# Gate products of an encoder kernel: two passes of the rounded format, with one set of one-hot rows made by ScalarE

## The chip, the cores and the metric

The kernel runs on one core of a Trainium2 chip. The metric is the device time of one execution in microseconds (us); several executions are timed and the median is given. TensorE (PE in the rows), VectorE (DVE), ScalarE (ACT), GpSimd (POOL) and the queues that issue transfers (SP and POOL) run side by side and wait for one another on semaphores.

## The reference, cut to what matters

One encoder layer over 768 tokens of width 1024: RMSNorm, an input projection, neighbourhood attention and retention, an output projection, and a product-key expert mixer (PEER). The mixer is what the change touches:

```python
gates = softmax(best_s)                  # 8 heads x 16 chosen experts = 128 per token
def block(xt, e, g):
    ue = u[e]
    a = gelu(einsum('td,tkd->tk', xt, ue))
    ve = v[e]
    return einsum('tk,tkd->td', g * a, ve)
```

There are 128 x 128 = 16384 experts; an expert is a pair (i, j) of key numbers.

## The kernel before, in words

The 768 tokens are six tiles of 128. Three of them (0 to 2, "sparse") fetch their chosen rows of `v` by indirect transfers and add them on VectorE ("visits": a `scalar_tensor_tensor` of 1024 columns each). The other three (3 to 5, `DENSE`) are computed against all experts. For these the kernel needs a dense table of gates: for each token t a 128 x 128 matrix G(j, i), which holds the gate of expert (i, j) where it was chosen and 0 elsewhere.

The expert loop has 256 **steps**. Steps 0 to 127 are for tiles 0 and 1, steps 128 to 255 for tiles 2 to 5. In a step SP loads 128 rows of `u` into `raw` (512 KB); ScalarE rounds them into `sp_hi` (`u_hi`, L691); the rest `raw - sp_hi` goes into `sp_lo` (by POOL up to step 183, L469, and by VectorE from step 184, L1583); TensorE makes 24 products of the rounded format `float32r` (`exact`, L805: hi x hi, hi x lo, lo x hi for 8 slices of the width) into one PSUM bank; ScalarE applies gelu (L699) and SP stores the result. In the second half `raw` has two slots, so the load of step s+2 waits for the split of step s, and PSUM has two banks, so step s waits for the gelu of step s-2.

The **gates** are made inside the same loop, in three windows of 16 steps (`GATES_AT`: steps 184 to 199 for tile 3, 209 to 224 for tile 4, 234 to 249 for tile 5). In a step of a window two groups of four tokens are done. For a group, VectorE writes two sets of one-hot rows for the 128 choices k of each token: `hot_b[k, j]` is 1 where j is the second key of choice k (one instruction, L1497), and `hot_a[k, i]` is the gate where i is the first key of choice k (four instructions, L1501). TensorE multiplies them for each of the four tokens (`gates`, L1051, plain float32, 128 x 128 x 128), and ScalarE copies the four products out of PSUM into `stage` (L765). TensorE does group one, half of the step's 24 products, group two, the other half. VectorE makes the rows of step s+1 during step s, after the split of step s+1: rows of group one, one visit, rows of group two, the other visits. The buffers hold four groups (`HOT`).

The transposed key numbers and gates come from `turned_choice` (L1485) into `idx_t`, once for each of the three tiles, before the first window. After the windows of tiles 3 and 4, SP stores `stage` to memory in eight parts of 1 MB (`store_part`, L366), one a step. After step 255 a third phase multiplies the gated activations with `v`; its first two loads of `v` (`load_v`, 512 KB each) are issued in step 232.

## Time and profile before

| what | value |
|---|---|
| median of 3 runs | 2527.94 us (2519.12 to 2534.35) |
| the profiled execution | 2519.59 us, of it 2517.8 us between the first and the last instruction |
| TensorE busy | 2389.7 us (95%), granted clock 0.975 in the mean |
| VectorE, ScalarE, GpSimd busy | 1828.6 us (73%), 927.4 us (37%), 1332.9 us (53%) |
| steps 128 to 255 | about 1139 to 1963 us of the span |
| the three windows | about 1445.7 to 1562.6, 1622 to 1744.9, 1808 to 1930.9 us |

Busy shares are means over the whole span; what a change in a window is worth is read from the window. The clock is given as a share of 2.4 GHz (1.00), the lower level being 0.50 (1.2 GHz). A matrix product in plain float32 stands in the trace as two passes (so a group of four tokens is "x8"), one in the rounded format as one; both are named f32 in the rows.

### The profile page before, as it was taken

Reading aid. Unit: us, or ns where it says so; the run is one execution under the profiler, and the core shown is the slowest. Engines: PE = TensorE matmul, PEld = TensorE weight load, DVE = VectorE, ACT = ScalarE, POOL = GpSimd, SP = SyncE. Lnnn points to the kernel's source line nnn. Section 1 sums busy time; section 2 is a strip of 40 time slices with the busy share of each in tenths; the row PEclk is TensorE's granted clock in tenths of the full one; section 3 lists DMA queues with packets and bytes.
Section 4 is the critical chain, followed back from the end, with each engine's and each line's share of the span. In section 5 each row is a group of like instructions: output and inputs, shape, how many; then the busy total and the mean of one; then the engine's idle time right before and its main releaser. Section 6 shows DMA issues by size and latency. Waiting matters only on the chain.

```text
span 2517.8 us, 34594 instructions
## 1 busy us (share of the span) xinstructions
PE 2389.7 (95%) x12777; PEld 2033.9 (81%) x12777; DVE 1828.6 (73%) x3571; ACT 927.4 (37%) x1426; POOL 1332.9 (53%) x892
## 2 busy tenths in 40 slices
PE   7988999999999898899999999899799999999997
PEld 7868999999866667788888888687688788878786
DVE  4673796454378788659897298597597688888886
ACT  4443444654333322333333333233233333333333
POOL 0000698000466674564444367588586388888860
PEclk9987999999999899999999999999999999999999
DMA  5433677877766665573444478978978899999994
GB/s 166 156 130 123 206 223 221 262 218 229 241 199 213 196 219 201 198 254 117 139 150 138 149 244 259 349 237 261 362 243 275 315 332 344 347 348 347 341 369 161
DMA packets 252679, 596.84 MB, mean 237 GB/s; under 512 B 35792, under 2 KB 118224, under 8 KB 251872
## 3 DMA queue, kind: packets, MB, share of 16 engines
q1 hardware_dynamic: 182496, 385.69, 45.8%
q0 software_dynamic: 67712, 201.61, 23.9%
q10 hardware_dynamic: 2304, 7.34, 0.9%
q8 instruction: 102, 1.67, 0.3%
q14 instruction: 65, 0.53, 0.1%
HBM read 521.12 MB, written 73.40 MB: 236 GB/s over the span
## 4 chain that ended last, share of the span: by engine, by line
PE 35%; POOL 17%; issue 4%; DMA 4%; DVE 4%; ACT 2%; SPq 1%; DVEq 0%; ACTq 0%
PE ps L805 28%; POOL a_got L478 9%; POOL picked L473 8%; PE ps L835 3%; DMA raw<-in_experts 3%; PE ps L1051 2%; DMA picked<-in_experts,vidx 1%; SPq L358 1%; DVE acc L1534 1%; DVE acc_odd L1534 1%; PE ps L1024 1%; POOL sp_lo L469 0%; PE ps L851 0%; ACT sp_hi L691 0%; DVE att L1317 0%
## 5 line engine op out<-in xcount | busy, mean ns | idle before, releaser
L473 POOL DMA_INDIRECT picked<-in_experts,vidx x384 | 517.7, 1348 | 542.6 <-PE ps L805 219.4
L805 PE MATMUL ps<-ht_hi,sp_hi 128*128 128x256 f32 (+1 forms) x2048 | 701.4, 342 | 17.4 <-DVE sp_lo L1583 14.4
L805 PE MATMUL ps<-ht_lo,sp_hi 128*128 128x256 f32 (+1 forms) x2048 | 690.4, 337 | 0.0
L805 PE MATMUL ps<-ht_hi,sp_lo 128*128 128x256 f32 (+1 forms) x2048 | 689.7, 337 | 0.0
L478 POOL DMA_INDIRECT a_got<-acts,aidx x384 | 514.9, 1341 | 127.5 <-issue 116.1
L469 POOL TENSOR_TENSOR sp_lo<-raw,sp_hi 128x1024 fp32r<-128x1024 f32 x112 | 296.9, 2666 | 453.0 <-ACT sp_hi L691 453.0
L805 PEld LDWEIGHTS ps<-ht_hi,sp_hi 128*128 128x128 f32 x2048 | 390.1, 190 | 61.4 <-DVE sp_lo L1583 19.1
L805 PEld LDWEIGHTS ps<-ht_hi,sp_lo 128*128 128x128 f32 x2048 | 389.5, 190 | 40.7
L805 PEld LDWEIGHTS ps<-ht_lo,sp_hi 128*128 128x128 f32 x2048 | 390.2, 191 | 36.4
L1583 DVE TENSOR_TENSOR sp_lo<-raw,sp_hi 128x1024 fp32r<-128x1024 f32 x144 | 176.3, 1224 | 223.1 <-ACT sp_hi L691 222.8
L699 ACT ACTIVATE act_g<-ps 128x256 f32<-128x256 f32 (+1 forms) x256 | 125.8, 491 | 527.2 <-PE ps L805 525.3
L805 PE MATMUL ps<-v_hi,w_hi 128*128 128x512 f32 x768 | 302.5, 394 | 9.0 <-DVE v_lo L1574 4.7
L691 ACT ACTIVATE sp_hi<-raw 128x1024 fp32r<-128x1024 f32 x256 | 269.3, 1054 | 89.5 <-DMA raw<-in_experts 89.4
L805 PE MATMUL ps<-v_hi,w_lo 128*128 128x512 f32 x768 | 300.0, 391 | 0.0
L805 PE MATMUL ps<-v_lo,w_hi 128*128 128x512 f32 x768 | 300.0, 391 | 0.0
L1534 DVE SCALAR_TENSOR_TENSOR acc<-picked,wts,acc 128x1024 f32<-128x1024 f32 x192 | 245.4, 1278 | 26.1 <-DMA picked<-in_experts,vidx 25.7
L709 ACT ACTIVATE v_hi<-v_raw 128x1024 fp32r<-128x1024 f32 x128 | 135.8, 1061 | 340.9 <-PE ps L805 335.7
L1534 DVE SCALAR_TENSOR_TENSOR acc_odd<-picked,wts,acc_odd 128x1024 f32<-128x1024 f32 x189 | 241.7, 1279 | 19.8 <-DMA picked<-in_experts,vidx 19.8
L1115 DVE TENSOR_TENSOR sp_lo<-raw,sp_hi 128x1024 fp32r<-128x1024 f32 x104 | 126.8, 1223 | 160.8 <-ACT sp_hi L530 148.2
L1574 DVE TENSOR_TENSOR v_lo<-v_raw,v_hi 128x1024 fp32r<-128x1024 f32 x128 | 156.6, 1223 | 74.4 <-ACT v_hi L709 74.3
L805 PEld LDWEIGHTS ps<-v_hi,w_hi 128*128 128x128 f32 x768 | 144.8, 188 | 48.6 <-issue 11.5
L805 PEld LDWEIGHTS ps<-v_hi,w_lo 128*128 128x128 f32 x768 | 144.8, 189 | 30.5
(187 smaller groups left out, 3608.2 us busy)
## 6 DMA issues: line engine op xcount, KB each, us to landing
raw<-in_experts SPq DMA_DIRECT2D x256, 512.0 KB, 3.9
v_raw<-in_experts SPq DMA_DIRECT2D x128, 512.0 KB, 5.9
raw<-in_front SPq DMA_DIRECT2D x104, 512.0 KB, 3.7
acts<-act_g SPq DMA_DIRECT2D x128, 256.0 KB, 3.3
act_in<-acts SPq DMA_DIRECT2D x128, 192.0 KB, 5.9
acts<-act_g SPq DMA_DIRECT2D x128, 128.0 KB, 2.2
gates<-stage SPq DMA_DIRECT2D x16, 1024.0 KB, 11.4
g_in<-gates SPq DMA_DIRECT2D x128, 128.0 KB, 5.9
```

Source lines behind the costliest of these rows:

```text
L469: pool.tensor_tensor(sp_lo[:, k], raw[:, k], sp_hi[:, k].bitcast(F32), ALU.subtract).then_inc(S["u_lo"], 1)
L473: pool.indirect_dma_start(picked[n % SLOTS][:, :], None, v_rows, bass.IndirectOffsetOnAxis(ap=vidx[:, n // P, n % P:n % P + 1], axis=0)).t ...
L478: pool.indirect_dma_start(a_got[:, n // P, n % P:n % P + 1], None, acts[n // P // 2], bass.IndirectOffsetOnAxis(ap=aidx[:, n // P, n % P:n ...
L691: act.activation(sp_hi[:, k], raw[:, k], ACT.Copy).then_inc(S["u_hi"], 1)
L699: act.activation(act_g[q][:, step % 2], ps[:, step % 2, 0:TILES[q] * P], ACT.Gelu_apprx_tanh).then_inc(S["gelu_done"], 1)
L709: act.activation(v_hi[r % 3][:, :], v_raw[:, r % RING], ACT.Copy).then_inc(S["v_hi"], 1)
L805: last = pe.matmul(out, l, r, start=start and k == 0, stop=stop and k == 2, skip_group_check=True)
L835: last = pe.matmul(ps[:, n % 2, 0:w], lhs, x, start=e == 0, stop=e == 23, skip_group_check=True)
L1115: dve.tensor_tensor(sp_lo[:, k], raw[:, k], sp_hi[:, k].bitcast(F32), ALU.subtract).then_inc(S["lo_ready"], 1)
L1534: last = dve.scalar_tensor_tensor(o[:, :], row, w, o[:, :], ALU.mult, ALU.add)
L1574: dve.tensor_tensor(v_lo[r % 3][:, :], v_raw[:, r % RING], v_hi[r % 3][:, :].bitcast(F32), ALU.subtract).then_inc(S["v_lo"], 1)
L1583: dve.tensor_tensor(sp_lo[:, k], raw[:, k], sp_hi[:, k].bitcast(F32), ALU.subtract).then_inc(S["u_lo_dve"], 1)
```

## The change

The gate is split as the other operands are: a rounded part and a remainder. The products of a token become two of the rounded format that add up in PSUM: `hot_b` with `hot_a` (gate's rounded part) and `hot_b` with `hot_lo` (its remainder). VectorE now writes `hot_lo` with the instruction that wrote `hot_a`. ScalarE writes `hot_a`, in two instructions for each token: the distance |i - key| (Abs, its bias read from `idx_t`), then Relu(gate - gate x distance), its scale and its bias read from `idx_t` and `gate_hi`; between the four Abs and the four Relu of a group it waits for its own writes. `turned_choice` makes four tables in place of three. `hot_lo` takes the place of two `v` buffers, so the first two loads of `v` wait for the last gate product and move from step 232 to step 251; some other buffers get new addresses.

```diff
-        idx_t = sb("idx_t", A0 + 16 * KB, [P, 3, SPARSE, P])
-        hot_a = sb("hot_a", A0, [P, HOT, 4, P])
-        hot_b = sb("hot_b", A0 + 8 * KB, [P, HOT, 4, P])
+        idx_t = sb("idx_t", A0 + 16 * KB, [P, 4, SPARSE, P])
+        gate_hi = sb("gate_hi", A0 + 22 * KB, [P, SPARSE, P], F32R)
+        hot_a = sb("hot_a", A0, [P, HOT, 4, P], F32R)
+        hot_lo = sb("hot_lo", A0 + 32 * KB, [P, HOT, 4, P], F32R)
+        hot_b = sb("hot_b", A0 + 8 * KB, [P, HOT, 4, P], F32R)
...
-                if step == STEPS - 24:
-                    sp.wait_ge(S["tk_chosen"], NT)
+                if step == STEPS - 5:
+                    sp.wait_ge(S["gate_mm"], 32 * SPARSE)
                     for r in range(2):
                         load_v(r)
...
+            def hot_rows(t, g):
+
+                n = 32 * (t - SPARSE) + g
+                if n >= HOT:
+                    act.wait_ge(S["gate_mm"], n - HOT + 1)
+                act.wait_ge(S["idx_ready"], t - SPARSE + 1)
+                for k in range(4):
+                    tok = 4 * g + k
+                    last = act.activation(hot_a[:, g % HOT, k, :], s["iota"][:, :], ACT.Abs, scale=-1.0,
+                                          bias=idx_t[:, 0, t - SPARSE, tok:tok + 1])
+                last.then_inc(S["hot_dist"], 1)
+                act.wait_ge(S["hot_dist"], n + 1)
+                for k in range(4):
+                    tok = 4 * g + k
+                    last = act.activation(hot_a[:, g % HOT, k, :], hot_a[:, g % HOT, k, :].bitcast(F32), ACT.Relu,
+                                          scale=idx_t[:, 2, t - SPARSE, tok:tok + 1],
+                                          bias=gate_hi[:, t - SPARSE, tok:tok + 1].bitcast(F32))
+                last.then_inc(S["hot_a_ready"], 1)
...
             for step in range(N_KEYS, STEPS):
                 exponents(step)
+                window = gate_window(step + 1)
+                if window:
+                    for g in range(2):
+                        hot_rows(window[0], window[1] + g)
                 window = gate_window(step)
...
                 pe.wait_ge(S["hot_ready"], n + 1)
+                pe.wait_ge(S["hot_a_ready"], n + 1)
...
                 for k in range(4):
-                    last = pe.matmul(ps[:, 2 + g % HOT, tile_cols(k)], hot_b[:, g % HOT, k, :], hot_a[:, g % HOT, k, :],
-                                     start=True, stop=True, skip_group_check=True)
+                    pe.matmul(ps[:, 2 + g % HOT, tile_cols(k)], hot_b[:, g % HOT, k, :], hot_a[:, g % HOT, k, :],
+                              start=True, stop=False, skip_group_check=True)
+                    last = pe.matmul(ps[:, 2 + g % HOT, tile_cols(k)], hot_b[:, g % HOT, k, :], hot_lo[:, g % HOT, k, :],
+                                     start=False, stop=True, skip_group_check=True)
...
-                dve.tensor_copy(idx_t[:, :, t - SPARSE, :], ps[:, 6, 0:3 * P].rearrange("p (c n) -> p c n", c=3)
-                                ).then_inc(S["idx_ready"], 1)
+                dve.tensor_copy(idx_t[:, 0:2, t - SPARSE, :], ps[:, 6, 0:2 * P].rearrange("p (c n) -> p c n", c=2))
+                steps.add(dve.tensor_copy(gate_hi[:, t - SPARSE, :], ps[:, 6, 2 * P:3 * P]))
+                steps.settle()
+                dve.tensor_scalar(idx_t[:, 2, t - SPARSE, :], gate_hi[:, t - SPARSE, :].bitcast(F32), -1.0, None,
+                                  ALU.mult)
+                dve.tensor_tensor(idx_t[:, 3, t - SPARSE, :], ps[:, 6, 2 * P:3 * P],
+                                  gate_hi[:, t - SPARSE, :].bitcast(F32), ALU.subtract).then_inc(S["idx_ready"], 1)
...
-                    last = dve.tensor_scalar(hot_a[:, g % HOT, q, :], s["iota"][:, :], idx_t[:, 0, t - SPARSE, tok:tok + 1],
-                                             idx_t[:, 2, t - SPARSE, tok:tok + 1], ALU.is_equal, ALU.mult)
+                    last = dve.tensor_scalar(hot_lo[:, g % HOT, q, :], s["iota"][:, :], idx_t[:, 0, t - SPARSE, tok:tok + 1],
+                                             idx_t[:, 3, t - SPARSE, tok:tok + 1], ALU.is_equal, ALU.mult)
```

On ScalarE, the order of instructions of the kernel before, from the gelu of step 183 to the rounding that follows step 184 (`act_g` is gelu's output, `sp_hi` the rounded `u`, `stage` the copy of the gate products):

```order
L699 ACTIVATE act_g_109<-ps 128x512
L691 ACTIVATE sp_hi<-raw 128x1024
L765 ACTIVATE stage<-ps 128x128x4 x2
L699 ACTIVATE act_g_109<-ps 128x512
L691 ACTIVATE sp_hi<-raw 128x1024
```

The same place on ScalarE in the changed kernel (its line numbers are the changed kernel's: L702 is gelu, L694 the rounding, L791 the copy; L713 is the Abs, L719 the Relu):

```order
L702 ACTIVATE act_g_109<-ps 128x512
L694 ACTIVATE sp_hi<-raw 128x1024
L713 ACTIVATE hot_a<-iota,idx_t 128x128 x4
L719 ACTIVATE hot_a<-hot_a,gate_hi,idx_t 128x128 x4
L713 ACTIVATE hot_a<-iota,idx_t 128x128 x4
L719 ACTIVATE hot_a<-hot_a,gate_hi,idx_t 128x128 x4
L791 ACTIVATE stage<-ps 128x128x4 x2
L702 ACTIVATE act_g_109<-ps 128x512
L694 ACTIVATE sp_hi<-raw 128x1024
```

Sixteen instructions of 128 columns (the rows for the next step) now stand ahead of the copies, the gelu and the rounding of a step, in 48 steps. No table load is added: the whole program has 29 before and after.

On TensorE, the first gate group of step 184 and what stands around it, before:

```order
L805 MATMUL ps<-ht_lo_52,sp_hi 128x512
L805 MATMUL ps<-ht_hi_50,sp_lo 128x512
L1051 MATMUL ps<-hot_a,hot_b 128x128 x4
L805 MATMUL ps<-ht_hi_50,sp_hi 128x512
L805 MATMUL ps<-ht_lo_52,sp_hi 128x512
```

The same place on TensorE in the changed kernel (L831 is the line of `exact`):

```order
L831 MATMUL ps<-ht_hi_50,sp_lo 128x512
L1078 MATMUL ps<-hot_a,hot_b 128x128
L1080 MATMUL ps<-hot_lo,hot_b 128x128
L1078 MATMUL ps<-hot_a,hot_b 128x128
L1080 MATMUL ps<-hot_lo,hot_b 128x128
L1078 MATMUL ps<-hot_a,hot_b 128x128
L1080 MATMUL ps<-hot_lo,hot_b 128x128
L1078 MATMUL ps<-hot_a,hot_b 128x128
L1080 MATMUL ps<-hot_lo,hot_b 128x128
L831 MATMUL ps<-ht_hi_50,sp_hi 128x512
```

Four products became eight, at the same place in the step.

## Rows read from the trace of the kernel before

**Rows 1.** Busy time by stage: steps before the windows, window one, a store stage.
```profile
core 0: us, PE busy (x) PEld busy (x) DVE busy (x) ACT busy (x) POOL busy (x), PEclk, DMA share, GB/s
1140.00:1445.00 305.00, 304.74 (x1344) 250.73 (x1343) 228.96 (x766) 97.11 (x123) 140.65 (x55) 1.00 0.42 141
1445.70:1562.60 116.90, 116.90 (x645) 101.37 (x645) 107.61 (x203) 42.72 (x66) 82.09 (x62) 1.00 0.75 245
...
1744.90:1811.00 66.10, 55.16 (x232) 43.28 (x231) 31.85 (x36) 15.12 (x19) 38.73 (x35) 0.97 1.05 365
```
**Rows 2.** Timeline of ScalarE around the first window (start, length; idle before in brackets).
```profile
1440.49 0.60 ACT L699 ACTIVATE act_g<-ps 128x512 f32<-128x512 f32 x1 [3.89 <-PE ps L805]
...
1445.93 0.60 ACT L699 ACTIVATE act_g<-ps 128x512 f32<-128x512 f32 x1 [3.89 <-PE ps L805]
...
1453.19 0.60 ACT L699 ACTIVATE act_g<-ps 128x512 f32<-128x512 f32 x1 [2.14 <-PE ps L805]
1453.68 1.05 ACT L691 ACTIVATE sp_hi<-raw 128x1024 fp32r<-128x1024 f32 x1
1454.63 0.59 ACT L765 ACTIVATE stage<-ps 128x512 f32<-128x512 f32 x1
```
**Rows 3.** Timeline of TensorE in step 184: group one, a product, group two.
```profile
1445.74 1.05 PE L1051 MATMUL ps<-hot_a,hot_b 128*128 128x128 f32 x8
1446.55 0.48 PE L805 MATMUL ps<-ht_hi,sp_hi 128*128 128x512 f32 x1
...
1449.37 1.05 PE L1051 MATMUL ps<-hot_a,hot_b 128*128 128x128 f32 x8
```
**Rows 4.** Timeline of VectorE in the second window: one step from split to split.
```profile
1626.16 1.22 DVE L1583 TENSOR_TENSOR sp_lo<-raw,sp_hi 128x1024 fp32r<-128x1024 f32 x1
...
1627.89 1.11 DVE L1501 TENSOR_SCALAR hot_a<-iota,idx_t 128x128 f32<-128x128 f32 x4
...
1632.94 1.22 DVE L1583 TENSOR_TENSOR sp_lo<-raw,sp_hi 128x1024 fp32r<-128x1024 f32 x1
```
**Rows 5.** Waits in the windows and between: total, times, longest.
```profile
PE ps L1051 <- DVE hot_a L1501: 14.1, 6, 4.0
```
**Rows 6.** Timeline of TensorE: the first groups after these waits, windows two and three.
```profile
1622.20 2.07 PE L1051 MATMUL ps<-hot_a,hot_b 128*128 128x128 f32 x8 [3.57 <-DVE hot_a L1501]
...
1808.23 1.16 PE L1051 MATMUL ps<-hot_a,hot_b 128*128 128x128 f32 x8 [2.69 <-DVE hot_a L1501]
...
1819.77 1.77 PE L1051 MATMUL ps<-hot_a,hot_b 128*128 128x128 f32 x8 [3.98 <-DVE hot_a L1501]
```
**Rows 7.** TensorE's busy time and granted clock in a stretch of the first front.
```profile
core 0: us, PE busy (x), PEclk, DMA share, GB/s
201.70:217.00 15.30, 15.30 (x72) 0.50 0.11 35
```
**Rows 8.** Timeline of TensorE: rounded products of 128 columns, then of 256.
```profile
221.78 0.41 PE L851 MATMUL ps<-ht_lo,sp_hi 128*128 128x128 f32 x1
221.99 0.41 PE L851 MATMUL ps<-ht_hi,sp_lo 128*128 128x128 f32 x1
...
1046.64 0.28 PE L851 MATMUL ps<-ht_hi,sp_hi 128*128 128x256 f32 x1
1046.76 0.28 PE L851 MATMUL ps<-ht_lo,sp_hi 128*128 128x256 f32 x1
```
**Rows 9.** Timeline of ScalarE: own writes awaited; eight instructions with a pointer scale.
```profile
1018.45 0.18 ACT L543 ACTIVATION_READ_ACCUMULATOR junk<-x 128x1 f32 x1
1018.73 1.06 ACT L543 ACTIVATE junk<-x 128x1024 f32<-128x1024 f32 x1
...
1036.72 2.18 ACT L564 ACTIVATE ht_hi<-ps,g 128x128 fp32r<-128x128 f32 x8 [3.81 <-PE ps L817]
1038.74 1.11 ACT L530 ACTIVATE sp_hi<-raw 128x1024 fp32r<-128x1024 f32 x1
```
**Rows 10.** Groups by line and shape: exponentials that read a pointer bias from SBUF.
```profile
L610 ACT ACTIVATE na_p<-na_sc,nmx 128x512 f32<-128x512 f32 x32 | 23.1, 723 | 100.0 <-DVE nmx L1246 100.0
...
L610 ACT ACTIVATE na_p<-na_sc,nmx 128x256 f32<-128x256 f32 x16 | 8.2, 510 | 22.0 <-DVE nmx L1246 22.0
```
**Rows 11.** SP's queue: the first two loads of `v`, step 232.
```profile
1800.71 5.02 SPq L377 DMA_DIRECT2D v_raw<-in_experts  x2
```

More of the change, by code:

```diff
@@ L181, in encoder_program @@
                   for i, at in enumerate((0, 4 * KB, 8 * KB, 12 * KB, V0 + 19 * KB + 512))]
-        v_raw = sb("v_raw", A0 + 32 * KB, [P, RING, 1024])
+        v_raw = [sb(f"v_raw{k}", A0 + at * KB, [P, 1024]) for k, at in enumerate((32, 36, 44, 28))]
         v_hi = [sb(f"v_hi{k}", A0 + at * KB, [P, 1024], F32R) for k, at in enumerate((0, 4, 48))]
         v_lo = [sb(f"v_lo{k}", A0 + at * KB, [P, 1024], F32R) for k, at in enumerate((8, 12, 60))]
-        act_in = [sb(f"act_in{k}", A0 + at * 512, [P, HALF]) for k, at in enumerate((42, 45, 112, 115))]
-        g_in = sb("g_in", A0 + 52 * KB, [P, RING, 2 * P])
+        act_in = [sb(f"act_in{k}", A0 + at * 512, [P, HALF]) for k, at in enumerate((104, 107, 112, 115))]
+        g_in = [sb(f"g_in{k}", at, [P, 2 * P])
+                for k, at in enumerate((W0 + 34 * KB, W0 + 35 * KB, A0 + 40 * KB, A0 + 41 * KB))]
         w_f = sb("w_f", 16 * KB, [P, 2, HALF])
@@ L210, in encoder_program @@
             "dve_step", "pool_step", "sc_done", "evac", "tk_first", "tk_second", "tk_diff", "tk_exp",
-            "tk_chosen", "idx_turned", "idx_ready", "hot_ready",
+            "tk_chosen", "idx_turned", "idx_ready", "hot_ready", "hot_dist", "hot_a_ready",
             "gate_mm", "gate_evac", "gate_out3", "gate_out4", "fg_in",
@@ L376, in load_v @@
             def load_v(r):
-                sp.dma_start(v_raw[:, r % RING, :], a["experts"][r, 1]).then_inc(v_in[r % RING], 16)
+                sp.dma_start(v_raw[r % RING][:, :], a["experts"][r, 1]).then_inc(v_in[r % RING], 16)
             def load_weights(r):
                 sp.dma_start(act_in[r % RING][:, :], acts_rows[1][r, :, P:]).then_inc(act_in_done[r % RING], 16)
-                sp.dma_start(g_in[:, r % RING, :], a["gates"][r, :, SPARSE * P:(NT - 1) * P]
+                sp.dma_start(g_in[r % RING][:, :], a["gates"][r, :, SPARSE * P:(NT - 1) * P]
                              ).then_inc(gate_in[r % RING], 16)
@@ L708, in v_part @@
                     act.wait_ge(S["y_done"], r - 2)
-                act.activation(v_hi[r % 3][:, :], v_raw[:, r % RING], ACT.Copy).then_inc(S["v_hi"], 1)
+                act.activation(v_hi[r % 3][:, :], v_raw[r % RING][:, :], ACT.Copy).then_inc(S["v_hi"], 1)
             def exponents(step):
@@ L1559, in weights @@
                 dve.tensor_tensor(w_f[:, r % 2, 2 * P:], act_in[r % RING][:, 2 * P:], stage[:, r, :], ALU.mult)
-                dve.tensor_tensor(w_f[:, r % 2, 0:2 * P], act_in[r % RING][:, 0:2 * P], g_in[:, r % RING], ALU.mult
+                dve.tensor_tensor(w_f[:, r % 2, 0:2 * P], act_in[r % RING][:, 0:2 * P], g_in[r % RING][:, :], ALU.mult
                                   ).then_inc(S["w_ready"], 1)
@@ L1573, in v_part @@
                     dve.wait_ge(S["a_done"], STEPS)
-                dve.tensor_tensor(v_lo[r % 3][:, :], v_raw[:, r % RING], v_hi[r % 3][:, :].bitcast(F32), ALU.subtract
+                dve.tensor_tensor(v_lo[r % 3][:, :], v_raw[r % RING][:, :], v_hi[r % 3][:, :].bitcast(F32), ALU.subtract
                                   ).then_inc(S["v_lo"], 1)
```

## Prediction

> **What bounds the kernel now.** I read first the busy time by stage, since the change touches one loop only. In window one TensorE is busy 116.90 of 116.90 us; VectorE follows with 107.61 and ScalarE has 42.72 [rows 1]. So there TensorE is the bound, VectorE is close behind it, and ScalarE is the idle engine to which the change gives work. The timelines give the step. A plain step lasts 5.44 us from gelu to gelu (1440.49 to 1445.93), a window step 7.26 (1445.93 to 1453.19), and in it ScalarE still waits 2.14 us for TensorE before a gelu [rows 2]. The difference is two gate groups of 0.91 each; on TensorE's own timeline a group's eight passes take 0.81 us until the next product starts, about 0.10 a pass, and the rest is the change of shape [rows 3]. VectorE goes from split to split in 6.78 us (1626.16 to 1632.94) [rows 4]. Then I read the waits: TensorE waits six times for the one-hot rows, 14.1 us together [rows 5]. The first waits of windows two and three, 3.57 and 2.69, come when a load of `u` was late; a third, 3.98, falls in step 235 [rows 6].
>
> **TensorE: what the rounded format costs.** Removed are 384 plain products, which are 768 passes of 128 columns; added are 768 rounded products of 128 columns. A group is eight passes before and after, so the question is one pass. The trace has rounded products of 128 columns only at half clock: at a granted 0.50 [rows 7] they start 0.21 us apart [rows 8], which halved for the full clock is 0.107. A rounded product of 256 columns starts 0.12 after the one ahead at full clock [rows 8]. So a pass costs between 0.107 and 0.12 where it cost about 0.10, and a group 0.91 to 1.01. I take 0.91: no gain, and a step of 7.25; the other end is a step of 7.45.
> The Trainium skill, TensorE: Matmul & The Clock Gate, section LDWEIGHTS (loading the stationary operand), says that a weight load takes its columns over 1.2 in ns whatever the other sizes, which speaks against the change: 107 ns for each of eight loads a group, before as after. By that rule the group is 0.85 plus the change of shape, the same 0.91, and the trace agrees with its 0.10 to 0.107.
>
> **ScalarE: sixteen instructions a step.** Their price is worked out from start to start.
> Without a pointer: gelu (512 columns from PSUM) to rounding 0.49, rounding (1024 from SBUF) to copy 0.95 [rows 2]. A column costs (723 - 510)/256 = 0.83 ns [rows 10], so the fixed part is 0.06 for PSUM and 0.10 for SBUF. With one pointer: eight of 128 columns from PSUM in 2.02 us (1036.72 to 1038.74) [rows 9], 0.253 each, less 0.107 of columns 0.146; so a pointer costs 0.08.
> Abs: 0.107 + 0.10 + 0.08 = 0.285. Relu has two pointers, which no row shows; the second costs between 0 and the 0.10 by which the exponential's fixed 0.297 [rows 10] exceeds the rounding's 0.20 (1.05 less 0.85 of columns [rows 2]). I take 0.08, the start-to-start price of the first: 0.365.
> The wait for its own writes: the fourth Abs must end, 0.107 + 0.297 = 0.404, and after an awaited end the next starts 0.10 later (1018.63 to 1018.73 [rows 9]).
> A group: 3 x 0.285 + 0.404 + 0.10 + 4 x 0.365 = 2.82; two 5.64. The old work of a step: 0.49 + 0.95 and two copies at 0.49, 2.42. Together **8.06 us a step against TensorE's 7.25**. Gelu, rounding and copies stand behind the new rows in one queue, so nothing lets ScalarE go faster than this sum.
>
> **How much of it reaches the end.** Take the end of TensorE's step 182 as 0. ScalarE does gelu and rounding until 1.44, the first group for 184 until 4.26, the second until 7.08; TensorE starts 184 at 5.44, unhindered. Gelu and rounding until 8.52, first group for 185 at 11.34; TensorE is free at 12.69, 1.35 to spare. The spare shrinks by 0.81 a step: 0.54 for step 186, a wait of 0.27 for 187, and 0.81 more in each of the 12 steps to 199: 10.0 us a window, 30.0 for three. Behind step 249 no rows are wanted and nothing more is lost.
> Given back: of the 14.1 us of waits the two that open windows two and three stay; the other 14.1 - 3.57 - 2.69 = 7.8 lie inside windows in which TensorE would wait for ScalarE anyhow, while VectorE, 1.3 us a step short of the new pace, catches up. The 3.98 of them also loses a cause: the two loads of `v`, 5.02 us in SP's queue in step 232 [rows 11], stood ahead of a load of `u` in a stage whose transfers are saturated (share 1.05, 365 GB/s [rows 1]).
> At their new place in step 251 the loads move 1 MB, which at 365 GB/s is 2.9 us if nothing hides it, 0 if a plain step's spare does; I take 1.
>
> At no cost: `hot_lo` has the instructions that `hot_a` had. If writing the rounded format slowed them, which no row shows, VectorE's 6.78 could grow by 1.28 a step, 0.16 on each of eight that start 0.28 apart (1.11 for four, overlapped [rows 4]), before it passed ScalarE. `turned_choice` gets three more small instructions and a wait for each of three tiles, at about 0.28 some 3 us; they lie ahead of window one, where VectorE is busy 229 of 305 us and TensorE does not wait [rows 1]. Without that cover they cost those 3 us. New addresses move no wait: what lay there is last used by work awaited earlier. TensorE's waits of at most 0.8 us between steps are shorter than those after which passes ran slower (2.07 for eight after 3.57 [rows 6]).
>
> **Sum.** 30.0 - 7.8 + 1 = +23.2 on the profiled execution's 2519.6: 2542.8. The median shown is 8.35 above that execution, and I carry this distance: **2551 us**.
>
> **Rivals.**
> *ScalarE keeps up, nothing gained or lost.* Where the second pointer is free, a step is 8.06 - 8 x 0.08 = 7.42, the spare (2.3 at step 185) shrinks by 0.17 a step and lasts the window. Only the `v` loads' 4 us come back: 2524; with TensorE at 7.45, 48 x 0.2 = 9.6 more, 2534. For it: no row has two pointers. Against: the first one shows its price start to start.
> *Faster.* A rounded pass of 128 columns could cost half of 256 columns at full clock, 0.06; a group would save 0.4 and TensorE's step fall to 6.4. This pays only where ScalarE is below 7.25, say at 0.253 for all sixteen: group 3 x 0.253 + 0.384 + 0.10 + 4 x 0.253 = 2.25, step 6.92 (VectorE's floor is 6.78). 48 x 0.33 + 4 = 20 faster: 2508. Against: at half clock 128 columns take 256 cycles' time (0.21 us at 1.2 GHz), not 128.
> *Much slower.* If the short instructions did not overlap at all, a group would be 4 x 0.404 + 0.10 + 4 x 0.50 = 3.7, a step 9.8, and three windows about 112 less the 6.8: 2633. Against: every row in a run starts about 0.1 before the end of the one ahead [rows 2, 9].
> *The dear pointers.* At 0.10 for each: Abs 0.305, Relu 0.405, group 3.04, step 8.50; 1.25 a step from step 186 on, some 17 a window: 51 - 6.8 = 44, 2572.
> The Trainium skill, ScalarE: Activation LUTs, section What ACT_TABLE_LOAD costs, gives 93 ns for each pointer operand and an overlap of 93 ns between neighbours. By it, as an estimate, Abs is 0.29, Relu 0.39 and the step 8.3, about 9 us over my sum; the rows' 0.08 and 0.10 lie around its price, and the two-pointer case no run here shows yet.
>
> **How the numbers follow.** ScalarE as the bound at about 8.06 (2537 to 2572 with its prices): 0.62. ScalarE keeps up (2520 to 2534): 0.22. Faster by the halved pass: 0.06. Slower than 2575 by missing overlap or a wait not seen here: 0.10. The range 2520 to 2575 leaves out the last two; the likeliest case's own range is 2537 to 2572. A measurement of this kernel tells about 0.5% from no change, 12.6 us: slower is the likeliest case without its lowest part and the last, 0.65; the same is the second case and that part, 0.28; faster 0.07.
>
> **What would show it.** Right: in the windows TensorE waits about 0.8 us a step for ScalarE's `hot_a`, from the third or fourth step on; ScalarE is busy without gaps and its gelus 8.1 apart; a group's eight passes keep 0.8 us; Relu starts 0.08 further apart than Abs. Wrong: gelus 7.25 apart with ScalarE waiting for TensorE (second pointer free), passes 0.06 apart (halved), TensorE waiting for `hot_lo` (VectorE slowed), or waits behind step 251 for `u` (the `v` loads).

## The result, and the profile after

The changed kernel takes **2551.81 us** (median of 5 runs, 2545.84 to 2552.59) against 2528.09 us before (5 runs, 2519.12 to 2535.09): a ratio of 1.0093, 95% interval 1.0067 to 1.0119. It is slower, by 23.7 us. The profiled execution took 2552.28 us, of it 2550.5 in the span.

The busy time by stage comes first: the changed kernel's first window and the store stage behind it, with the columns of [rows 1].

```profile
core 0: us, PE busy (x) PEld busy (x) DVE busy (x) ACT busy (x) POOL busy (x), PEclk, DMA share, GB/s
...
1446.40:1574.50 128.10, 121.54 (x646) 100.22 (x645) 108.03 (x203) 125.56 (x312) 79.20 (x61) 1.00 0.68 217
1574.50:1633.00 58.50, 51.82 (x205) 40.78 (x204) 24.30 (x21) 13.10 (x17) 29.01 (x28) 0.91 1.04 343
```

The window is 11.2 us longer than in [rows 1], and two engines have changed places: TensorE, busy all of the time before, now idles 6.6 us, and ScalarE, busy 42.72 us before, is busy 125.56 of 128.10. VectorE has the same 108 us of work as before.

ScalarE's timeline in that window, from one gelu (L702) to the next, answers to [rows 2]: L694 is the rounding of `u`, L713 the Abs, L719 the Relu, L791 the copies.

```profile
1448.41 0.58 ACT L702 ACTIVATE act_g<-ps 128x512 f32<-128x512 f32 x1
1448.89 1.05 ACT L694 ACTIVATE sp_hi<-raw 128x1024 fp32r<-128x1024 f32 x1
1449.84 1.27 ACT L713 ACTIVATE hot_a<-iota,idx_t 128x128 fp32r<-128x128 f32 x4
1451.14 1.65 ACT L719 ACTIVATE hot_a<-hot_a,gate_hi,idx_t 128x128 fp32r<-128x128 f32 x4
1452.70 1.27 ACT L713 ACTIVATE hot_a<-iota,idx_t 128x128 fp32r<-128x128 f32 x4
1454.00 1.66 ACT L719 ACTIVATE hot_a<-hot_a,gate_hi,idx_t 128x128 fp32r<-128x128 f32 x4
1455.56 1.06 ACT L791 ACTIVATE stage<-ps 128x512 f32<-128x512 f32 x2
1456.51 0.58 ACT L702 ACTIVATE act_g<-ps 128x512 f32<-128x512 f32 x1
```

From gelu to gelu it is 8.10 us (1448.41 to 1456.51), with no gap between the rows: ScalarE doesn't wait in this step, nor in any from the gelu of step 183 to that of step 199. Its two groups take 2.86 each (1449.84 to 1452.70) and the old work 2.38.

TensorE's timeline in the same window answers to [rows 3]: the start of group one of step 187, then group two of that step, then the start of group one of step 188.

```profile
1469.16 0.33 PE L1078 MATMUL ps<-hot_a,hot_b 128*128 128x128 f32 x1 [0.47 <-DVE hot_lo L1535]
...
1472.91 0.22 PE L1078 MATMUL ps<-hot_a,hot_b 128*128 128x128 f32 x1
1472.97 0.28 PE L1080 MATMUL ps<-hot_lo,hot_b 128*128 128x128 f32 x1
1473.08 0.27 PE L1078 MATMUL ps<-hot_a,hot_b 128*128 128x128 f32 x1
...
1473.75 0.45 PE L831 MATMUL ps<-ht_hi,sp_hi 128*128 128x512 f32 x1
...
1477.27 0.33 PE L1078 MATMUL ps<-hot_a,hot_b 128*128 128x128 f32 x1 [0.52 <-DVE hot_lo L1535]
```

Eight passes, 0.11 apart but for the first two, take 0.84 us until the next product (1472.91 to 1473.75). Group one of step 187 has waited 0.47, the first such wait of the window, and group one of step 188 0.52; the trace names VectorE's `hot_lo` as the one that came last. The list of waits, from 1440 us to 2000 us (total, times, longest), puts all of TensorE's waits for rows there:

```profile
DVE sp_lo L1617 <- ACT sp_hi L694: 156.0, 68, 16.8
...
PE ps L1078 <- DVE hot_lo L1535: 25.2, 40, 3.6
```

In [rows 5] TensorE waited six times for rows, now forty times. The first line says that VectorE itself waits for ScalarE's rounding in nearly every step (68 times, where before's list has 45), so the name `hot_lo` can't be taken at its word. An experiment below settles it.

Where the time went, from the gelus on ScalarE's timelines of both profiled executions (32.7 us between them: before's own execution lies at the low end of its kernel's runs, after's at the high end):

| from the gelu of step to that of step | before | after | difference |
|---|---|---|---|
| start to 182 | 1440.49 | 1441.25 | +0.8 |
| 182 to 199, window one | 121.50 | 132.72 | +11.2 |
| 199 to 209, store stage | 69.34 | 75.85 | +6.5 |
| 209 to 224, window two | 113.51 | 117.46 | +4.0 |
| 224 to 235, store stage | 84.10 | 81.92 | -2.2 |
| 235 to 249, window three | 101.55 | 109.31 | +7.8 |
| 249 to 255 | 32.64 | 32.64 | 0 |
| 255 to the end | 554.67 | 559.35 | +4.7 |

The windows account for 22.9 us. The rest is in stages whose instructions the change left alone; how far it belongs to the change is taken up below.

### The profile page after: what moved, and what is told of

Read it like the earlier page. It is cut to its first block, busy times and chain, and to the rows that moved or that the text cites. A ratio compares the mean times of both kernels' runs of the same rounds, so it can differ in the third digit from the quotient of the medians.

```text
span 2550.5 us, 35463 instructions
## 1 busy us (share of the span) xinstructions
PE 2405.1 (94%) x12777; PEld 2032.4 (80%) x12777; DVE 1833.3 (72%) x3580; ACT 1187.6 (47%) x2194; POOL 1294.4 (51%) x892
## 3 DMA queue, kind: packets, MB, share of 16 engines
q8 instruction: 102, 1.67, 0.3%
## 4 chain that ended last, share of the span: by engine, by line
PE 24%; ACT 14%; POOL 14%; issue 5%; DMA 4%; DVE 4%; SPq 1%; DVEq 0%; ACTq 0%
PE ps L831 20%; POOL a_got L481 7%; POOL picked L476 6%; ACT hot_a L719 4%; ACT hot_a L713 4%; DMA raw<-in_experts 3%; PE ps L861 3%; ACT sp_hi L694 2%; ACT stage L791 2%; SPq L361 1%; ACT act_g L702 1%; PE ps L1050 1%; DMA picked<-in_experts,vidx 1%; DVE acc L1568 1%; DVE acc_odd L1568 1%
## 5 line engine op out<-in xcount | busy, mean ns | idle before, releaser
L476 POOL DMA_INDIRECT picked<-in_experts,vidx x384 | 477.6, 1244 | 613.2 <-PE ps L831 219.7
L831 PE MATMUL ps<-ht_hi,sp_hi 128*128 128x256 f32 (+1 forms) x2048 | 702.1, 343 | 17.1 <-DVE sp_lo L1617 14.3
L831 PE MATMUL ps<-ht_hi,sp_lo 128*128 128x256 f32 (+1 forms) x2048 | 693.0, 338 | 0.0
L831 PE MATMUL ps<-ht_lo,sp_hi 128*128 128x256 f32 (+1 forms) x2048 | 692.6, 338 | 0.0
L831 PEld LDWEIGHTS ps<-ht_hi,sp_hi 128*128 128x128 f32 x2048 | 391.2, 191 | 61.6 <-DVE sp_lo L1617 18.5
L831 PEld LDWEIGHTS ps<-ht_hi,sp_lo 128*128 128x128 f32 x2048 | 390.9, 191 | 43.3
L831 PEld LDWEIGHTS ps<-ht_lo,sp_hi 128*128 128x128 f32 x2048 | 391.2, 191 | 37.6
L702 ACT ACTIVATE act_g<-ps 128x256 f32<-128x256 f32 (+1 forms) x256 | 125.0, 488 | 426.2 <-PE ps L831 424.2
L831 PE MATMUL ps<-v_hi,w_hi 128*128 128x512 f32 x768 | 301.8, 393 | 14.7 <-DVE w_lo L1600 9.2
L694 ACT ACTIVATE sp_hi<-raw 128x1024 fp32r<-128x1024 f32 x256 | 269.3, 1053 | 78.6 <-DMA raw<-in_experts 78.3
L831 PE MATMUL ps<-v_hi,w_lo 128*128 128x512 f32 x768 | 299.9, 391 | 0.0
L831 PE MATMUL ps<-v_lo,w_hi 128*128 128x512 f32 x768 | 299.8, 390 | 0.0
L831 PEld LDWEIGHTS ps<-v_hi,w_hi 128*128 128x128 f32 x768 | 144.8, 188 | 53.1 <-DVE v_lo L1608 15.0
L831 PEld LDWEIGHTS ps<-v_hi,w_lo 128*128 128x128 f32 x768 | 144.7, 188 | 30.5
```

The lines of the kernel that those rows point to most:

```text
L476: pool.indirect_dma_start(picked[n % SLOTS][:, :], None, v_rows, bass.IndirectOffsetOnAxis(ap=vidx[:, n // P, n % P:n % P + 1], axis=0)).t ...
L694: act.activation(sp_hi[:, k], raw[:, k], ACT.Copy).then_inc(S["u_hi"], 1)
L702: act.activation(act_g[q][:, step % 2], ps[:, step % 2, 0:TILES[q] * P], ACT.Gelu_apprx_tanh).then_inc(S["gelu_done"], 1)
L831: last = pe.matmul(out, l, r, start=start and k == 0, stop=stop and k == 2, skip_group_check=True)
```

## The experiments

Ten kernels ran beside the kernel before, in three batches whose medians for before are 2524.94, 2527.5 and 2526.82 us; each ratio below is to before in the same batch, with its 95% interval. "One pass" means a single rounded product for a token. Each kernel has one profile, so what a profile shows of late steps can be that one execution's.

**Is it ScalarE, and is it the second pointer?** My theory: ScalarE's 16 instructions set the step, and the Relu's second pointer is what lifts them over TensorE. Rival: VectorE's `hot_lo`, which the waits name.

The first kernel takes the second pointer away. The distance is 0 or at least 1 and a gate at most 1, so Relu(gate - distance) gives the same rows, and the expectation below is wrong to say that the values differ:

```diff
-                                          scale=idx_t[:, 2, t - SPARSE, tok:tok + 1],
+                                          scale=-1.0,
```

> The changed kernel with the Relu's scale as the constant -1 in place of a pointer (the rows' values then differ from the gate, so this part of the computation is changed). If ScalarE's sum sets the step: a Relu's start-to-start time falls from 0.39 to 0.29 us, a group from 2.86 to 2.46, the step from 8.10 to about 7.3, which is TensorE's own; the time falls to 2523 to 2533 us. If TensorE's products or VectorE's rows set the 8.10, nothing changes: about 2551 us.

Measured: 2517.06 us (2513.40 to 2525.23), ratio to before 0.9969 (0.9941 to 0.9996): the way expected, and some 6 us below the range. ScalarE's timeline of this kernel, one step of window one:

```profile
1483.22 0.59 ACT L702 ACTIVATE act_g<-ps 128x512 f32<-128x512 f32 x1
...
1484.65 1.28 ACT L713 ACTIVATE hot_a<-iota,idx_t 128x128 fp32r<-128x128 f32 x4
1485.96 1.28 ACT L719 ACTIVATE hot_a<-hot_a,gate_hi 128x128 fp32r<-128x128 f32 x4
1487.14 1.27 ACT L713 ACTIVATE hot_a<-iota,idx_t 128x128 fp32r<-128x128 f32 x4
...
1490.59 0.59 ACT L702 ACTIVATE act_g<-ps 128x512 f32<-128x512 f32 x1
```

Four Relu go from 1.56 us (1454.00 to 1455.56 in the changed kernel) to 1.18 (1485.96 to 1487.14), 0.39 to 0.295 each: a second pointer costs 0.095. The step falls from 8.10 to 7.37, and the whole loss is gone; ScalarE still has no gap in it, but its sum now meets the 7.35 that TensorE needs with these passes (below). One operand of one instruction decided the sign.

The second kernel leaves ScalarE alone and lightens VectorE: one instruction in place of the four of `hot_lo`, which then holds zeros (the gate's remainder is left out).

```diff
-                for q in range(4):
-                    tok = 4 * g + q
-                    last = dve.tensor_scalar(hot_lo[:, g % HOT, q, :], s["iota"][:, :], idx_t[:, 0, t - SPARSE, tok:tok + 1],
-                                             idx_t[:, 3, t - SPARSE, tok:tok + 1], ALU.is_equal, ALU.mult)
+                last = dve.tensor_tensor(hot_lo[:, g % HOT], s["iota"][:, None, :].broadcast_to([P, 4, P]),
+                                         idx_t[:, 2, t - SPARSE, 4 * g:4 * g + 4, None].broadcast_to([P, 4, P]), ALU.is_equal)
```

> The changed kernel with VectorE writing the four remainder tiles of a group as zeros in one instruction of 0.60 us in place of four that take 1.03 (so the gate's remainder is left out). If ScalarE sets the step: it stays 8.10 and the time 2547 to 2554 us, with TensorE's waits now ending with hot_a. If VectorE sets it, as the list of waits names it: the step falls by up to 0.86 a step, to about 7.3, and the time to about 2530 us.

Measured: 2545.58 us (2541.92 to 2547.41), 1.0077 (1.0048 to 1.0105); the step stays at 8.10, as expected if ScalarE sets it. Three timelines of one moment of this kernel show why; ScalarE's Relu first:

```profile
1488.12 1.65 ACT L719 ACTIVATE hot_a<-hot_a,gate_hi,idx_t 128x128 fp32r<-128x128 f32 x4
```

VectorE's `hot_lo` for the same group:

```profile
1488.69 0.69 DVE L1533 TENSOR_TENSOR hot_lo<-iota,idx_t 128x512 fp32r<-128x512 f32 x1
```

TensorE's first product of it:

```profile
1489.87 0.30 PE L1078 MATMUL ps<-hot_a,hot_b 128*128 128x128 f32 x1 [0.53 <-DVE hot_lo L1533]
```

VectorE is done at 1489.38, ScalarE at 1489.77, TensorE starts at 1489.87. The trace still names VectorE, though it was done half a microsecond before the start and ScalarE 0.10: the name can be wrong. The rival falls: it is ScalarE.

**What do the two passes cost TensorE?** The kernel before, with both passes in the rounded format and the same rows for both:

```diff
-        hot_a = sb("hot_a", A0, [P, HOT, 4, P])
-        hot_b = sb("hot_b", A0 + 8 * KB, [P, HOT, 4, P])
+        hot_a = sb("hot_a", A0, [P, HOT, 4, P], F32R)
+        hot_b = sb("hot_b", A0 + 8 * KB, [P, HOT, 4, P], F32R)
...
+                    pe.matmul(ps[:, 2 + g % HOT, tile_cols(k)], hot_b[:, g % HOT, k, :], hot_a[:, g % HOT, k, :],
+                              start=True, stop=False, skip_group_check=True)
...
-                                     start=True, stop=True, skip_group_check=True)
+                                     start=False, stop=True, skip_group_check=True)
```

> The kernel before with rounded tiles and two rounded products for each token, both with the same hot_a (the gates come out doubled), ScalarE and VectorE with the work of before. If a rounded pass of 128 columns costs 0.107 us: a group stays at 0.91, the step at 7.25 and the time at 2523 to 2533 us. If it costs 0.12: step 7.45, about 2538 us. If it costs half of 256 columns, 0.06: the step falls towards VectorE's 6.78, about 2508 us.

Measured: 2523.37 us (2514.98 to 2536.53), 1.0012 (0.9979 to 1.0045), a step of 7.35 where before has 7.25. TensorE's timeline of this kernel, the first group of window one:

```profile
1445.90 0.22 PE L1051 MATMUL ps<-hot_a,hot_b 128*128 128x128 f32 x1
1445.96 0.28 PE L1053 MATMUL ps<-hot_a,hot_b 128*128 128x128 f32 x1
1446.07 0.27 PE L1051 MATMUL ps<-hot_a,hot_b 128*128 128x128 f32 x1
...
1446.74 0.45 PE L805 MATMUL ps<-ht_hi,sp_hi 128*128 128x512 f32 x1
```

Eight passes in 0.84 us, as in the changed kernel, where [rows 3] have 0.81. The format buys TensorE nothing here and costs it 0.05 a group, by the step. VectorE's four instructions write the rounded format here in no longer a time than the plain one before (1.10 to 1.12 us for the four, in the changed kernel's timeline too).

**Does the new place of the two loads of `v` count?** The kernel before with that edit alone:

```diff
-                if step == STEPS - 24:
-                    sp.wait_ge(S["tk_chosen"], NT)
+                if step == STEPS - 5:
+                    sp.wait_ge(S["gate_mm"], 32 * SPARSE)
```

> The kernel before with one edit: the first two loads of v move from step 232 to step 251, behind the last gate product. If they delay a load of u in the store stage: the wait of 3.98 us in step 235 goes, steps 233 to 235 fall from 30 us to about 25, nothing is lost in steps 251 to 255 and the first v step, and the time falls by 3 to 5 us (ratio 0.998 to 0.9985, at the edge of what five rounds tell). If the load is hidden at either place: no change in steps 233 to 235.

Measured: 2526.32 us (2513.69 to 2541.81), 0.9986 (0.9962 to 1.0010): no difference that can be told. Of what I expected, the wait in step 235 did go (the gelu of step 235 follows that of 234 by 7.68 us, where before has 11.25), but this profile has late steps elsewhere. The profiles of all kernels give a little more. From the last gelu to the end, the seven with the loads in step 251 take 557.1 us in the mean (555.3 to 559.4), the five with them in step 232 take 555.0 (554.0 to 556.2): some 2 us lost. From the gelu of step 224 to that of 235 the same two sets take 81.2 and 83.9: some 2.7 us gained, though this kernel by itself shows 83.7. Small, opposite, and near nothing in sum.

**Can the cheap half be kept by sharing the rows?** Three of four tokens on ScalarE, the fourth by VectorE (an instruction of 0.28 more a group), both pointers left in:

```diff
-                for k in range(4):
+                for k in range(3):
...
+                tok = 4 * g + 3
+                last = dve.tensor_scalar(hot_a[:, g % HOT, 3, :], s["iota"][:, :], idx_t[:, 0, t - SPARSE, tok:tok + 1],
+                                         gate_hi[:, t - SPARSE, tok:tok + 1].bitcast(F32), ALU.is_equal, ALU.mult)
```

> The changed kernel with the rounded rows of three of a group's four tokens by ScalarE and of the fourth by VectorE. If ScalarE sets the step: ScalarE has 2.38 + 2 x 2.18 = 6.7 us a step, VectorE 6.78 + 2 x 0.26 = 7.3, TensorE 7.25, so the step is about 7.3 and the time 2524 to 2536 us. If VectorE sets it: the step grows by 0.5 from 8.10, about 2575 us.

Measured: 2556.49 us (2555.23 to 2565.85), 1.0142 (1.0076 to 1.0209). The calm steps do come down to 7.35, but others last 8 to 13 us, and the time is the worst of all: the step was as expected and the total was not. The list of waits of this kernel (total, times, longest; 1440 to 1975 us) shows a chain of two:

```profile
PE ps L1078 <- DVE hot_a L1538: 30.1, 14, 4.1
...
DVE acc L1571 <- DMA picked<-in_experts,vidx: 24.8, 15, 3.7
```

TensorE waits for VectorE's rows, and VectorE waits in a visit, ahead of those rows in its queue, for a fetched row that isn't there yet. The fetches are GpSimd's; its timeline in this kernel, before and during such a wait of VectorE:

```profile
1549.72 3.91 POOL L481 DMA_INDIRECT a_got<-acts,aidx  x1 [0.31 <-issue]
...
1558.31 0.94 POOL L476 DMA_INDIRECT picked<-in_experts,vidx  x1 [0.30 <-issue]
```

The same instruction takes 3.91 us while VectorE runs without a pause and 0.94 while VectorE stands still (its visit at 1560.31 had waited 3.12 us). A new theory, to be tested: VectorE's lack of pauses slows GpSimd's fetches until they no longer keep up with the steps.

**Halve TensorE's work and see.** By that theory a faster TensorE does not help, as long as VectorE makes all rows. The kernel before with rounded buffers, so that a token's product is one pass and the gate's remainder is left out:

```diff
-        hot_a = sb("hot_a", A0, [P, HOT, 4, P])
-        hot_b = sb("hot_b", A0 + 8 * KB, [P, HOT, 4, P])
+        hot_a = sb("hot_a", A0, [P, HOT, 4, P], F32R)
+        hot_b = sb("hot_b", A0 + 8 * KB, [P, HOT, 4, P], F32R)
```

> The kernel before with rounded tiles and one rounded product for each token (the gate's remainder is left out), ScalarE and VectorE with the work of before. If a rounded pass costs what a plain pass costs: a group falls from 0.91 to about 0.5 us, TensorE's step to 6.4, and VectorE sets the step at 6.8; 48 x 0.45 = 22 us less, about 2503 to 2508 us. If GpSimd, whose fetches took 3.25 us a visit in window one (two visits a step), cannot follow: waits of VectorE for picked rows take back part, 2508 to 2520 us. If the products were not what sets the windows: no change.

The expectation was missed altogether: 2550.54 us (2548.34 to 2556.50), 1.0100 (1.007 to 1.013), **slower** with half of TensorE's gate work. Calm steps take 6.36 us, but window one takes 128.6 from gelu to gelu where before takes 121.5. That is 7.7 us a step behind the gelu of step 183, so VectorE's own 6.78 [rows 4] doesn't account for it either. GpSimd's groups by line in 1446 to 1562 us (busy us, mean ns of one), of the kernel before:

```profile
L478 POOL DMA_INDIRECT a_got<-acts,aidx x31 | 43.7, 1409 | 9.4 <-issue 9.4
L473 POOL DMA_INDIRECT picked<-in_experts,vidx x31 | 38.7, 1249 | 30.9 <-DVE acc_odd L1534 25.0 <-issue 4.9 <-DVE acc L1534 1.0
```

and of the kernel with one pass:

```profile
L478 POOL DMA_INDIRECT a_got<-acts,aidx x25 | 49.7, 1988 | 7.6 <-issue 7.6
L473 POOL DMA_INDIRECT picked<-in_experts,vidx x25 | 44.1, 1765 | 19.0 <-DVE acc_odd L1534 11.7 <-issue 7.3
```

A step takes 62/16 = 3.9 fetches, and each has 0.30 us of issue ahead of it. Before, that is 3.9 x (1.33 + 0.30) = 6.4 us of GpSimd a step, inside TensorE's 7.25; with one pass 3.9 x (1.88 + 0.30) = 8.5, outside 6.36. GpSimd falls behind: 50 fetches in this stretch, where before did 62. The timelines of this kernel show how, GpSimd first:

```profile
1514.25 3.65 POOL L478 DMA_INDIRECT a_got<-acts,aidx  x1 [0.30 <-issue]
1518.21 2.52 POOL L473 DMA_INDIRECT picked<-in_experts,vidx  x1 [0.30 <-issue]
1521.03 0.94 POOL L478 DMA_INDIRECT a_got<-acts,aidx  x1 [0.30 <-issue]
```

VectorE at the same time:

```profile
1517.00 1.11 DVE L1501 TENSOR_SCALAR hot_a<-iota,idx_t 128x128 fp32r<-128x128 f32 x4
...
1519.82 1.11 DVE L1501 TENSOR_SCALAR hot_a<-iota,idx_t 128x128 fp32r<-128x128 f32 x4
1524.57 1.28 DVE L1534 SCALAR_TENSOR_TENSOR acc<-picked,wts,acc 128x1024 f32<-128x1024 f32 x1 [3.63 <-DMA picked<-in_experts,vidx]
```

and TensorE behind it:

```profile
1528.67 1.12 PE L1051 MATMUL ps<-hot_a,hot_b 128*128 128x128 f32 x4 [3.86 <-DVE hot_a L1501]
```

While VectorE runs on, fetches last 2.52 and 3.65; in its pause from 1520.9 to 1524.6 they last 0.94. The pause is itself the wait for a late fetch, and 4 us later TensorE pays for it with 3.86 and with passes at a lower clock behind it (1.12 us for a group here, 0.56 at 1521.47; the granted clock is 0.94 in the mean from 1485 to 1570).

**A dose of it.** If VectorE's load is the cause, taking rows off VectorE must bring the one-pass kernel down. Two kernels do so, with 2 and then 3 of four tokens on ScalarE by the cheap Relu, one rounded product, and the loads of `v` in step 251. Against the changed kernel, for 2:

```diff
-                for k in range(4):
+                for k in range(2):
...
-                                          scale=idx_t[:, 2, t - SPARSE, tok:tok + 1],
+                                          scale=-1.0,
...
-                    pe.matmul(ps[:, 2 + g % HOT, tile_cols(k)], hot_b[:, g % HOT, k, :], hot_a[:, g % HOT, k, :],
-                              start=True, stop=False, skip_group_check=True)
-                    last = pe.matmul(ps[:, 2 + g % HOT, tile_cols(k)], hot_b[:, g % HOT, k, :], hot_lo[:, g % HOT, k, :],
-                                     start=False, stop=True, skip_group_check=True)
+                    last = pe.matmul(ps[:, 2 + g % HOT, tile_cols(k)], hot_b[:, g % HOT, k, :], hot_a[:, g % HOT, k, :],
+                                     start=True, stop=True, skip_group_check=True)
...
-                for q in range(4):
+                for q in range(2, 4):
...
-                    last = dve.tensor_scalar(hot_lo[:, g % HOT, q, :], s["iota"][:, :], idx_t[:, 0, t - SPARSE, tok:tok + 1],
-                                             idx_t[:, 3, t - SPARSE, tok:tok + 1], ALU.is_equal, ALU.mult)
+                    last = dve.tensor_scalar(hot_a[:, g % HOT, q, :], s["iota"][:, :], idx_t[:, 0, t - SPARSE, tok:tok + 1],
+                                             gate_hi[:, t - SPARSE, tok:tok + 1].bitcast(F32), ALU.is_equal, ALU.mult)
```

> The changed kernel with one rounded product for each token (the gate's remainder is left out), a constant scale in the Relu, and hot_a of two tokens of a group by ScalarE, of the other two by VectorE. ScalarE 5.0 us a step, VectorE 5.8, TensorE 6.4: TensorE sets the step at 6.4, 48 x 0.85 = 41 us less than before, and the loads of v 4 more: 2480 to 2490 us. If GpSimd's fetches limit the visits at 6.5 to 6.8 a step: 2490 to 2505 us.

> The kernel with one rounded pass and shared rows, with three of four tokens by ScalarE in place of two; the gate's remainder is left out as there. TensorE's step stays 6.36, ScalarE's is about 6.2, VectorE is 0.56 us a step lighter. Third dose of the same cause: VectorE made four (2550.5), then two (2503.7), now one. If VectorE's load alone made the stalls, fewer steps above 6.36 and 2485 to 2500; if GpSimd's fetches by themselves cannot follow a step of 6.36 us, the time stays at 2500 to 2507; if ScalarE's queue now comes too late, steps of about 6.6 and 2505 to 2515.

Measured: with two tokens 2503.71 us (2501.05 to 2507.02), 0.9907 (0.9878 to 0.9935); with three 2491.34 (2487.25 to 2498.64), 0.9852 (0.9817 to 0.9886). So 2550.5, 2503.7, 2491.3 us as VectorE makes four, two and one of the four rows, with the same products on TensorE. With two tokens the time lies in the range that I gave for fetches that limit the visits, with three in that for VectorE's load alone. The fetches' mean in window one goes 1.88, 1.49, 1.50 us; the fetches of 2.5 us or more, from 1446 to 1950 us, go 58, 23, 7. By the means GpSimd's step is then 7.0, and with three tokens some steps of 7 to 11 us remain among those of 6.36. The kernels with shared rows also differ from the one-pass kernel in the place of the loads of `v`, but that alone was worth nothing that could be told; so the 47 us between the first two go with VectorE's load.

**The same relief for the whole computation.** The experiments point to the kernel before, plain float32 products and all, with some rows on ScalarE by the cheap Relu:

```diff
+            def hot_rows(t, g):
...
+                for k in range(2):
+                    tok = 4 * g + k
+                    last = act.activation(hot_a[:, g % HOT, k, :], hot_a[:, g % HOT, k, :], ACT.Relu, scale=-1.0,
+                                          bias=idx_t[:, 2, t - SPARSE, tok:tok + 1])
+                last.then_inc(S["hot_a_ready"], 1)
...
-                for q in range(4):
+                for q in range(2, 4):
```

> The kernel before, with plain float32 products as they were and the whole computation; only the rows hot_a of tokens 0 and 1 of a group are made by ScalarE (Abs, then Relu with the constant -1.0 as scale and the gate as its one pointer), those of tokens 2 and 3 by VectorE as before. The two loads of v stay in step 232. ScalarE's step is 2.42 + 2 x about 1.3 = 5.1 us, TensorE's 7.25, VectorE loses two instructions of 0.28 a group, 1.1 us a step. Theory that VectorE's lack of pauses is what makes GpSimd's fetches long (1.25 to 1.7 us in the mean before, 0.94 with VectorE idle) and the visits and stores behind them late: fetch means fall by 0.1 to 0.3 us, the windows' steps above 7.25 (8.32, 10.44, 7.72 in window two) go, and the time is 2508 to 2520. Rival that TensorE's 7.25 sets the windows and the late steps are the transfers' doing: 2520 to 2530, as before.

> As the kernel with two of four tokens by ScalarE, but three: VectorE makes one row set of four. ScalarE 2.42 + 2 x 1.9 = 6.2 us a step, still below TensorE's 7.25; VectorE 1.7 us a step lighter than before. By the theory of VectorE's pauses equal to the other or up to 5 us faster (2505 to 2520); by the rival 2520 to 2530.

Measured: with two tokens 2515.46 us (2509.09 to 2518.29), 0.9946 (0.9923 to 0.9969); with three 2515.48 (2511.32 to 2519.77), 0.9955 (0.9937 to 0.9974). Both are faster than before and after, within the range of the theory and outside that of its rival. But the traces don't show that shorter fetches are the reason. Before's profile has steps of 8.32, 10.44 and 7.72 us in window two, both of these none over 7.26, with fetches at 1.43 and 1.49 us there (1636 to 1745 us) against 1.67. The kernel with two passes alone, whose VectorE has the work of before and which is no faster, has no step over 7.35 in that window either, with fetches at 1.42. In window one the mean goes from 1.33 to 1.42 and 1.21, and the fetches of 2.5 us or more are 27 in before, 33 with two tokens and none with three, at the same time of 2515 us. Nor does a gain need a lighter VectorE: the kernel without the second pointer, whose VectorE writes as many rows as before, has 0.9969. So the gain is shown and its cause stays open. A third row on ScalarE adds nothing; in both the windows' steps are TensorE's 7.25.

## Why the prediction was right, point by point

The sign, the size (2551 predicted, 2551.81 measured) and the mechanism held; some terms were off and made up for each other, and that the size came out within 1 us is in part luck.

**TensorE.** I took a group at 0.91, with 1.01 as the other end. It is 0.95 (a step of 7.35 in the experiment on the passes): mis-sized by 0.04, without effect, since ScalarE set the pace. The halved pass at full clock didn't come: passes start 0.11 us apart at the granted 1.00. The rule of the Trainium skill, TensorE: Matmul & The Clock Gate, section LDWEIGHTS (loading the stationary operand), that a weight load of 128 columns takes 107 ns, agrees with these 0.11.

**ScalarE.** Predicted 8.06 a step, measured 8.10. Abs with its share of the own-write wait took 1.30 a group where I had 0.855 + 0.404 + 0.10 = 1.36; that wait is 0.03, not 0.10 (the Abs' end at 1451.11, the Relu at 1451.14). Four Relu took 1.56 where I had 1.46: the second pointer costs 0.095, not 0.08. The two errors cancel but for 0.04 a group, 0.08 a step, and the old work gives back 0.04 (2.38 for 2.42). The Trainium skill, ScalarE: Activation LUTs, section What ACT_TABLE_LOAD costs, gives 93 ns for a pointer; the 0.095 agrees with it.

**How much reaches the end.** I had 10.0 us a window from a wait that starts at step 187, and 7.8 given back: 22.2 net. TensorE's first wait for rows does come at step 187 (0.47 us at 1469.16, I had 0.27). The windows lost 11.2, 4.0 and 7.8, 22.9 together, and the stage from 224 to 235, where before had its wait of 3.98 [rows 6], gave back 2.2: 20.7 net. Window two lost least: before's profile has 4.7 us of late steps there (8.32, 10.44 and 7.72 against 7.25) and the changed kernel's none. Whether the slower pace hides them isn't shown, since they are also absent from the profile of the kernel with two passes alone.

The sum was for the profiled execution, +23.2, and that pair differs by 32.7: the other 12.0 us (0.8, 6.5 and 4.7 in the table) lie where I had put 1. The median agrees because I carried before's distance of 8.35 between profile and median over to the changed kernel, whose profiled execution lies 0.5 above its median. The windows were foreseen; that these two misses cancel was not.

**The loads of `v`.** I took +1 at the new place and a share in the 3.98 at the old one. The profiles say about +2 and -2.7, means over kernels that differ in other things too; the kernel with that edit alone says nothing that can be told from zero. Not settled, and too small to matter.

**What I didn't foresee in the profile.** The store stage behind window one took 6.5 us more, with a wait of TensorE of 3.25 for `sp_lo` at 1593.51 and a granted clock of 0.91, shown above. The same ten steps take 69.3 to 77.5 us over the kernels of this study, none of which edits them. The kernel with the lighter VectorE has the changed kernel's windows to 0.1 us (359.4 and 359.5 for the three) and 71.8 here. At a transfer share above 1 I put the 6.5 down to the spread of a stage that the transfers bound. That was argued, not shown; the same holds for the part of the last 4.7 us beyond the loads of `v`.

**The rivals.** "ScalarE keeps up" had the right condition (second pointer free) and nearly the right time: without the pointer the kernel takes 2517, 7 us under the 2524 to 2534 that I gave. The waits that I said would name `hot_a` name `hot_lo`, which I had listed as a sign of being wrong. VectorE's chain starts from the same rounding on ScalarE and, for the group at 1477.27, ends 0.1 us later (1477.22 against 1477.11); the kernel with the lighter VectorE shows that it doesn't set the pace.

## What to carry to other kernels

Work moved to an idle engine must be priced by its operands too: with 16 small instructions a step, one pointer more on eight of them was the difference between a kernel 0.3% faster and one 0.9% slower. The name behind a wait is at best that of the last arrival, and in one kernel here it was not even that; lighten the named engine, and if the step doesn't move, look at what both chains start from. And an engine's "free" time may be what another one lives on: halving TensorE's work brought the calm step, 6.36 us, under VectorE's own 6.78, GpSimd's fetches grew longer and the kernel slower, and taking rows off VectorE made it faster.

## What the runs showed of the hardware

GpSimd's indirect fetch takes 0.93 to 0.96 us when no instruction of VectorE overlaps it (524 fetches from 1446 to 1950 us in the twelve profiles), and up to 5.1 us otherwise (in the kernel with three of four tokens and both pointers). In the one-pass kernel, in 1446 to 1566 us, each of the 18 fetches of 2.5 us or more ends 0.20 to 0.22 us before the end of VectorE's four `hot_a` instructions, as the two shown above do (1517.90 and 1520.73 against 1518.11 and 1520.93), whatever of splits, visits and `hot_b` VectorE did before; that is 0.9 us after their start.

The start is what counts. In the plain kernel with two tokens on ScalarE VectorE's run has two such instructions and 0.60 us. GpSimd there, then VectorE:

```profile
1484.08 2.61 POOL L478 DMA_INDIRECT a_got<-acts,aidx  x1 [0.30 <-issue]
```

```profile
1485.78 0.60 DVE L1524 TENSOR_SCALAR hot_a<-iota,idx_t 128x128 f32<-128x128 f32 x2
1486.29 1.28 DVE L1557 SCALAR_TENSOR_TENSOR acc<-picked,wts,acc 128x1024 f32<-128x1024 f32 x1
```

The fetch ends at 1486.69, 0.91 us after the start of the run and 0.31 after its end, under a visit. Over the twelve profiles 263 of the 272 fetches of 2.5 us or more in 1446 to 1950 us end 0.86 to 0.94 us after the start of such a run, be it of four, two or one instructions. So a long fetch seems to be held while VectorE runs instructions that read two tensors, to get going when one begins that reads a single tensor (`iota` with two pointers), and then to take its 0.9 us even if a visit follows. In line with that, one fetch that began right behind such a run took 0.94 under a visit (1552.59 in the one-pass kernel). What exactly holds it stays open.

The Trainium skill, SBUF — State Buffer, section Who interferes with whom, says that a VectorE instruction with two SBUF inputs contends with a GpSimd instruction that reads SBUF; the rows agree as far as they go, though no run here shows what the fetch reads. The same section says that `tensor_scalar` is among the operations that can hold the shared ports, and here it is the one at whose start the long fetches get going.
